# Four neighbouring matrix rows per partition in the expert weight loads

## The chip, the cores and the metric

One core of one Trainium2 chip runs the kernel. The metric is device time in microseconds (us) of one execution: 1223.33 us is the median of three executions before the change (1222.9 to 1224.2).

## The reference, cut to what matters

The kernel computes one layer of a decoder for 256 tokens of width 1024, in float32: three token mixers whose gated sum is added to x, then a feed-forward part with 32 experts of which each token uses four, then a last normalisation. The change lies in the feed-forward part:

```python
def expert_block(args):
    xb, e = args
    gu = xb @ w_gu[e] + b_gu[e]                    # w_gu[e]: 1024 x 2048
    g = jnp.minimum(gu[:, :D_EXPERT], SWIGLU_LIMIT)
    lin = jnp.clip(gu[:, D_EXPERT:], -SWIGLU_LIMIT, SWIGLU_LIMIT)
    glu = g * jax.nn.sigmoid(SWIGLU_ALPHA * g)
    return ((lin + 1.0) * glu) @ w_down[e] + b_down[e]   # w_down[e]: 1024 x 1024
```

An expert's w_gu is 8 MiB and its w_down 4 MiB, 384 MiB over the 32 experts. Each is used once per execution with these inputs (the kernel can make further passes when an expert gets more than 64 tokens; the traced execution made one).

## The kernel before

The program is written out by hand for each engine; engines meet by semaphores alone. Up to about 300 us the mixers run. Their weight pieces go through the same memory that the experts use later.

**Where weights stand.** `ring` has 16 slots of 8 KB per partition (L140), two experts' w_gu: 8 chunks each, chunk c holding 128 rows of the matrix, experts with even numbers in slots 8 to 15, odd ones in slots 0 to 7. `dring` has 4 slots of 8 KB per partition (L141), one expert's w_down, two chunks of 128 rows a slot.

**Loads.** All weight loads are issued by SyncE (SP), in the order of its program. `up_pair` (L337) loads two neighbouring slots of `ring` in one transfer of 2 MiB: partition p gets matrix rows 2p and 2p + 1 of a block of 256 rows, which lie side by side in the source, so one run of 16 KB for each of 128 partitions. `down_piece` (L348) loads one slot of `dring` in the same way, 1 MiB in 128 runs of 8 KB. `expert_up` (L342) issues an expert's four pairs, each after a wait on `pieces_used` until both chunks that stood in the two slots have been used; `expert_down` (L352) issues four pieces, each after a wait on `downs_used` for its slot.

**Order.** While the mixers end (L360 to L376), the w_gu of experts 0 and 1 and the w_down of expert 0 are issued as slots come free. Then a loop (L379) issues, in each of 11 turns, w_gu of an even expert, w_down of the one before it, w_gu of the next, w_down of the even one: w_gu runs two experts ahead of TensorE, w_down one. The last eight experts go in order, w_gu and then w_down of each (L387 to L392); between the two stands w_down of expert 23 alone. A wait of SP holds back everything issued behind it.

**Work on an expert.** TensorE's loop (L1242) takes four experts a turn. For each: 64 matmuls with the expert's tokens (64 slots) against w_gu (L1256), each pair of chunks after a wait on that slot's semaphore; the gather of a later expert's tokens (L1220), adding the expert before into the sum (L1178), transposing the hidden values (L1276); then 32 matmuls against w_down (L1292), each slot after its own wait. DVE and ACT apply limits, sigmoid and product in between.

**Order of rows.** Since partition p holds rows 2p and 2p + 1, whatever multiplies the weights has to be in the same order. ACT writes the tokens `h2` so that even and odd rows are apart (L568), POOL loads the normalisation's gains in that order (`g_pairs`, L419), and DVE reads every second element of `hid` and `sg` when it writes their product to `g_sb` (L957).

Of the kernel before, what the change touches and what calls it, by code (L numbers as in the profile page):

```python
# [18 lines left out]
P = 128  # L19
# [6 lines left out]
E = 32  # L26
# [8 lines left out]
KC = D // P  # L35
TT = S // P
SLOTS = 64
# [77 lines left out]
def build(nc, a, out, scratch, ctx):  # L115
# [109 lines left out]
    hidT = region_r[:, 3072:3584]  # L225
    in_pairs = "p (j q c) -> p j c q"
    hid_pairs = hid.rearrange(in_pairs, j=2, c=2)
    sg_pairs = sg.rearrange(in_pairs, j=2, c=2)
    hid_even_odd = g_sb.rearrange("p (j c q) -> p j c q", j=2, c=2)

# [6 lines left out]
    w_slot = region_r[:, 6132:6133]  # L237
    g_pairs = region_r[:, 6140:6148]
    unused = region_r[:, 3584:3584 + TT * P]
# [15 lines left out]
    def sem(name):  # L255
        return ctx.enter_context(nc.semaphore(name))
# [5 lines left out]
    x_again_in, b_gu_in, b_down_in, router_in = sem("x_again_in"), sem("b_gu_in"), sem("b_down_in"), sem("router_in")  # L262
    final_gain_in, out_done, g_pairs_in = sem("final_gain_in"), sem("out_done"), sem("g_pairs_in")
    piece_in = [sem(f"piece_in{n}") for n in range(RING)]
# [37 lines left out]
    def _(sp):  # L302
# [33 lines left out]

        def up_pair(expert, slot, m):  # L337
            sp.dma_start(ring[:, slot:slot + 2, :].rearrange("p k n -> p (k n)"),  # L338
                         a["w_gu"][0, bass.ds(expert, 1), m * 256:(m + 1) * 256, :]
                         .rearrange("e (p k) n -> p (e k n)", k=2)).then_inc(piece_in[slot], 16)  # L340

        def expert_up(expert, slot0, uses):  # L342

            for m in range(KC // 2):
                sp.wait_ge(pieces_used, uses + 2 * m + 1)
                up_pair(expert, slot0 + 2 * m, m)

        def down_piece(expert, j):  # L348
            sp.dma_start(dring[:, j, :], a["w_down"][0, bass.ds(expert, 1), j * 256:(j + 1) * 256, :]
                         .rearrange("e (p c) n -> p (e c n)", c=2)).then_inc(down_in[j], 16)  # L350

        def expert_down(expert, uses):  # L352

            for j in range(DRING):
                sp.wait_ge(downs_used, uses + j)
                down_piece(expert, j)

        for n in range(MIX_RING):  # L360
            used = N_MIX - MIX_RING + 1 + n
            sp.wait_ge(pieces_used, used)
            if n < MIX_RING - 8 and n % 2:
                up_pair(0, 8 + n - 1, n // 2)
            elif n % 2:
                up_pair(1, n - (MIX_RING - 8) - 1, (n - (MIX_RING - 8)) // 2)
            if used == N_PROJ + 12:
                down_piece(0, 2)
            if used == N_PROJ + 17:
                down_piece(0, 0)  # L370
                down_piece(0, 1)
            if used == N_MIX - 1:
                up_pair(0, 14, 3)
            if used == N_MIX:
                up_pair(0, 12, 2)
        down_piece(0, 3)  # L376
        sp.wait_ge(passes_ready, 1)
        more = sp.value_load(more_i32[0:1, 0:1], min_val=0, max_val=PASSES - 1)
        with sp.Fori(0, more * (E // 2) + (E // 2 - 1 - IN_ORDER)) as i:  # L379
            expert_up((i * 2 + 2) % E, 8, i * 16 + (N_MIX - RING + 17))  # L380
            expert_down((i * 2 + 1) % E, i * 8 + 1)
            expert_up((i * 2 + 3) % E, 0, i * 16 + (N_MIX - RING + 25))
            expert_down((i * 2 + 2) % E, i * 8 + 5)
# [3 lines left out]
        expert_down(e0 - 1, downs + DRING * (e0 - 1))  # L387
        with sp.Fori(0, IN_ORDER) as i:
            for u in range(2):
                e = i * 2 + (e0 + u)  # L390
                expert_up(e, 8 * (1 - u), ups + e * KC)
                expert_down(e, downs + e * DRING)  # L392

        sp.wait_ge(pieces_used, more * (KC * E) + (KC * (E - 1) + N_MIX))
# [9 lines left out]
    def _(pool):  # L404
# [13 lines left out]
        pool.dma_start(b_rt, a["b_router"].broadcast_to([P, E])).then_inc(router_in, 16)  # L418
        pool.dma_start(g_pairs.rearrange("p (m k) -> p m k", k=2),  # L419
                       bass.AP(a["rows"].tensor, 16 * P, [[2, P], [256, 4], [1, 2]])).then_inc(g_pairs_in, 16)  # L420


    @block.scalar
    def _(act):
# [142 lines left out]
        for t in range(TT):  # L567
            act.activation(h2[:, t, :].rearrange("p (m k q) -> p m k q", m=4, k=2),  # L568
                           x2[:, t, :].rearrange("p (m q k) -> p m k q", m=4, k=2),
                           ACT.Copy, scale=norm[:, 2, 6 + t:7 + t]).then_inc(h2_sb, 1)  # L570
# [34 lines left out]
    def _(dve):  # L605
# [288 lines left out]
        def gathered_half(ps, n, half):  # L894

            dve.tensor_tensor(xg[n][:, 4 * half:4 * half + 4, :], ps[:, :].rearrange("p (c s) -> p c s", c=4),  # L896
                              g_pairs[:, 4 * half:4 * half + 4].unsqueeze(2).broadcast_to([P, 4, 2 * SLOTS]), ALU.mult)\
                .then_inc(xg_sb, 1)
# [34 lines left out]
        bias_selector(0)  # L933
        dve.wait_ge(g_pairs_in, 16)
        dve.wait_ge(gathered, 1)
# [7 lines left out]
        with dve.Fori(0, more * (E // 4) + E // 4) as i:  # L943
            for u in range(4):
# [11 lines left out]
                dve.wait_ge(sig_ready, s + 1)  # L956
                dve.tensor_tensor(hid_even_odd, hid_pairs, sg_pairs, ALU.mult).then_inc(hid_ready, 1)  # L957
                dve.wait_ge(w_slot_ready, s + 1)
# [31 lines left out]
    def _(pe):  # L990
# [250 lines left out]
        more = pe.value_load(more_i32[0:1, 0:1], min_val=0, max_val=PASSES - 1)  # L1241
        with pe.Fori(0, more * (E // 4) + E // 4) as i:  # L1242
            for u in range(4):
                s = i * 4 + u
                slot0 = 8 if u % 2 == 0 else 0

                pe.wait_ge(up_read, s + 1)
                bias_rows(0)
                for c in range(KC):
                    if u % 2 == 0 and c % 4 == 0:  # L1250
                        pe.wait_ge(xg_sb, s + 1 + c // 4)
                    if c % 2 == 0:
                        pe.wait_ge(piece_in[slot0 + c], i * 32 + 16 * (u // 2) + 16 * (loads_before(slot0 + c) + 1))
                    for k, ps in enumerate((gate_ps, lin_ps)):
                        for half in range(2):
                            last = mm(ps[64 * half:64 * half + 64, :], xg[u // 2][:, c, 64 * (u % 2):64 * (u % 2) + 64],  # L1256
                                      ring[:, slot0 + c, k * F + half * 512:k * F + half * 512 + 512],
                                      start=False, stop=(c == KC - 1))
# [27 lines left out]
                for c in range(KC):  # L1286
                    if c % 2 == 0:
                        pe.wait_ge(down_in[c // 2], (s + 1) * 16)
                    lhsT = hidT[:, (c % 4) * P + 64 * (c // 4):(c % 4) * P + 64 * (c // 4) + 64]
                    for half in range(2):  # L1290
# [3 lines left out]
                    if c % 2:  # L1294
                        last.then_inc(downs_used, 1)

        pe.wait_ge(b_down_in, 16)
# [43 lines left out]
```

## Time and profile before

| | |
|---|---|
| median of three executions | 1223.33 us |
| span of the profiled execution, first to last instruction | 1221.0 us |
| busy: TensorE matmul, its weight loads | 91%, 48% of the span |
| busy: VectorE (DVE), ScalarE (ACT) | 32%, 22% |
| moved by DMA | 452.06 MB in 74642 packets, mean 370 GB/s |
| w_gu transfers | 128 of 2048 KB, 29.6 us from issue to landing (median) |
| w_down transfers | 128 of 1024 KB, 27.2 us |

The page gives no other time of the profiled execution than its span; the median of the timed executions lies 2.3 us above it. The time from issue to landing holds the wait in the queue behind transfers issued before. The slices of a row are 1/40 of the span each, 30.5 us; a digit is tenths of busy time. PE is TensorE, PEld its weight load, SP the engine that issues the loads, SPq its queue of instructions.

### The profile page before, as it was taken

Reading aid. Unit: us, or ns where it says so; the run is one execution under the profiler, and the core shown is the slowest. Engines: PE = TensorE matmul, PEld = TensorE weight load, DVE = VectorE, ACT = ScalarE, POOL = GpSimd, SP = SyncE. Lnnn points to the kernel's source line nnn. Section 1 sums busy time; section 2 is a strip of 40 time slices with the busy share of each in tenths; the row PEclk is TensorE's granted clock in tenths of the full one; section 3 lists DMA queues with packets and bytes.
Section 4 is the critical chain, followed back from the end, with each engine's and each line's share of the span. In section 5 each row is a group of like instructions: output and inputs, shape, how many; then the busy total and the mean of one; then the engine's idle time right before and its main releaser. Section 6 shows DMA issues by size and latency. Waiting matters only on the chain.

```text
span 1221.0 us, 15367 instructions
## 1 busy us (share of the span) xinstructions
PE 1116.0 (91%) x6083; PEld 581.7 (48%) x6083; DVE 387.3 (32%) x716; ACT 263.7 (22%) x403; POOL 9.0 (1%) x11
## 2 busy tenths in 40 slices
PE   5999999998999988888888898898888899988886
PEld 4999999995343333333333333333333333333332
DVE  6657655574122212212121212122222222221213
ACT  5334475443011111111111111111111111111112
POOL 2000000000000000000000000000000000000000
PEclk8999999999999999999999999999999999999998
DMA  7984354667999999999999999999999999999994
GB/s 263 346 271 158 120 165 161 235 234 309 428 425 425 426 428 426 426 427 427 426 427 426 427 426 426 427 427 426 425 426 425 428 426 425 428 426 425 428 424 189
DMA packets 74642, 452.06 MB, mean 370 GB/s; under 512 B 5058, under 2 KB 36023, under 8 KB 41847
## 3 DMA queue, kind: packets, MB, share of 16 engines
q1 hardware_dynamic: 74055, 449.94, 90.3%
q0 software_dynamic: 560, 1.74, 0.5%
q8 instruction: 20, 0.33, 0.1%
q14 instruction: 7, 0.06, 0.0%
HBM read 450.60 MB, written 1.06 MB: 370 GB/s over the span
## 4 chain that ended last, share of the span: by engine, by line
DMA 50%; PE 43%; DVE 4%; SPq 1%; issue 1%; ACT 0%; DVEq 0%; ACTq 0%
DMA dring<-in_w_down_dram 40%; PE bank L1001 19%; PE bank L1256 10%; DMA ring<-in_w_gu_dram 9%; PE bank L1292 9%; SPq L338 1%; DVE region_r L954 1%; DVE region_r L957 1%; DVE region_r L950 1%; PE bank L1276 1%; DVE region_r L951 1%; PE bank L1226 1%; PE bank L1178 1%; DVE memT_low L645 0%; PE bank L1065 0%
## 5 line engine op out<-in xcount | busy, mean ns | idle before, releaser
L1256 PE MATMUL bank<-ring,region_x 128*64 128x512 f32 x2048 | 449.6, 595 | 14.4 <-DMA ring<-in_w_gu_dram 14.4
L1292 PE MATMUL bank<-dring,region_r 128*64 128x512 f32 x1024 | 241.2, 608 | 55.3 <-DMA dring<-in_w_down_dram 54.4
L1256 PEld LDWEIGHTS bank<-ring,region_x 128*64 128x64 f32 x2048 | 143.0, 137 | 300.6 <-issue 273.6
L1292 PEld LDWEIGHTS bank<-dring,region_r 128*64 128x64 f32 x1024 | 67.9, 138 | 214.4 <-DMA dring<-in_w_down_dram 109.1
L950 DVE TENSOR_SCALAR region_r<-bank 128x512 f32<-128x512 f32 x32 | 22.1, 692 | 371.3 <-PE bank L1256 371.3
L968 DVE SCALAR_TENSOR_TENSOR y_parts<-bank,region_r,y_parts 64x512 fp32r<-64x512 f32 x32 | 23.8, 744 | 338.1 <-ACT y_parts L589 338.1
L580 ACT ACTIVATE region_r<-region_r 128x512 f32<-128x512 f32 x32 | 20.1, 629 | 436.3 <-DVE region_r L950 436.3
L1001 PE MATMUL bank<-hT_high,w_high 128*128 128x256 f32 x384 | 111.0, 289 | 0.0
L1001 PE MATMUL bank<-hT_low,w_high 128*128 128x256 f32 x384 | 108.8, 283 | 0.0
L1001 PE MATMUL bank<-hT_high,w_low 128*128 128x256 f32 x384 | 108.8, 283 | 0.0
L655 DVE TENSOR_TENSOR w_low<-ring,w_high 128x2048 fp32r<-128x2048 f32 x39 | 89.2, 2290 | 55.4 <-ACT w_high L443 55.1
L443 ACT ACTIVATE w_high<-ring 128x2048 fp32r<-128x2048 f32 x40 | 76.4, 1911 | 73.2 <-PE bank L1001 71.2
L588 ACT ACTIVATE y_parts<-bank,region_r 64x512 fp32r<-64x512 f32 x32 | 21.8, 682 | 300.1 <-PE bank L1292 300.1
L1001 PEld LDWEIGHTS bank<-hT_high,w_high 128*128 128x128 f32 x384 | 73.7, 192 | 2.0 <-issue 1.7
L1001 PEld LDWEIGHTS bank<-hT_low,w_high 128*128 128x128 f32 x384 | 73.7, 192 | 0.5 <-issue 0.5
L1001 PEld LDWEIGHTS bank<-hT_high,w_low 128*128 128x128 f32 x384 | 73.7, 192 | 0.0
L1220 PE MATMUL bank<-region_r,region_h 128*128 128x128 f32 x544 | 66.2, 276 | 1.4 <-DVE region_r L890 1.4
L1220 PEld LDWEIGHTS bank<-region_r,region_h 128*128 128x128 f32 x544 | 63.4, 192 | 1.5 <-issue 1.5
L1178 PE MATMUL bank<-y_parts,scaT 128*128 128x512 f32 x132 | 47.6, 444 | 0.0
L585 ACT ACTIVATE region_r<-bank 128x512 f32<-128x512 f32 x32 | 19.1, 598 | 55.0 <-PE bank L1276 55.0
L1226 PE MATMUL bank<-b_parts,sel 128*128 128x512 f32 x65 | 29.2, 449 | 1.3 <-DVE region_x L896 0.7
L1276 PE MATMUL bank<-consts,region_r 128*128 128x128 f32 x128 | 21.0, 287 | 9.6 <-DVE region_r L957 9.6
(230 smaller groups left out, 909.1 us busy)
## 6 DMA issues: line engine op xcount, KB each, us to landing
ring<-in_w_gu_dram SPq DMA_DIRECT2D x128, 2048.0 KB, 29.6
dring<-in_w_down_dram SPq DMA_DIRECT2D x128, 1024.0 KB, 27.2
ring<-in_w_in_dram SPq DMA_DIRECT2D x26, 1024.0 KB, 9.6
ring<-in_w_mem_kv_dram SPq DMA_DIRECT2D x4, 1024.0 KB, 11.7
ring<-in_w_out_dram SPq DMA_DIRECT2D x4, 1024.0 KB, 4.8
ring<-in_w_br_conv_dram SPq DMA_DIRECT2D x2, 1024.0 KB, 5.0
ring<-in_w_br_att_dram SPq DMA_DIRECT2D x2, 1024.0 KB, 6.1
ring<-in_w_br_xatt_dram SPq DMA_DIRECT2D x2, 1024.0 KB, 5.2
```

What stands on the lines that cost most here:

```text
L443: act.activation(w_high[p % 3][:, :], ring[:, q, :], ACT.Copy).then_inc(w_high_ready, 1)
L588: act.activation(y_parts[0:64, 0:512], y_ps[0:64, :], ACT.Copy, scale=w_slot[0:64, :])
L655: dve.tensor_tensor(w_low[q][:, :], ring[:, q, :], w_high[p % 3][:, :].bitcast(fp32), ALU.subtract)\
L950: dve.tensor_scalar(g_sb, gate_ps[:, :], LIMIT, None, ALU.min).then_inc(g_ready, 1)
L968: dve.scalar_tensor_tensor(y_parts[64:128, 0:512], y_ps[0:64, :], w_slot[0:64, :], y_parts[0:64, 0:512].bitcast(fp32), ALU.mult, ALU.subtract)
L1001: ins = mm(dst, lhsT[l][at_l], rhs[r][at_r], start=first and n == 0, stop=last and n == 2)
L1178: last = mm(acc[t][half][:, :], scaT[n][:, t, :], y_parts[:, half * 512:half * 512 + 512], start=False, stop=stop)
L1220: last = mm(ps[:, c * P:(c + 1) * P], h2[:, t, at:at + P], gat[:, t, :], start=(t == 0), stop=(t == TT - 1))
L1226: mm((gate_ps, lin_ps)[k][:, :], sel[:, :], b_parts[:, k * 512:k * 512 + 512], start=True, stop=False)
L1256: last = mm(ps[64 * half:64 * half + 64, :], xg[u // 2][:, c, 64 * (u % 2):64 * (u % 2) + 64], ring[:, slot0 + c, k * F + half * 512:k * F ...
L1276: last = transpose(gate_ps[:, c * P:(c + 1) * P], g_sb[:, c * P:(c + 1) * P], ident)
L1292: last = mm(y_ps[64 * half:64 * half + 64, :], lhsT, dring[:, c // 2, at:at + 512], start=(c == 0), stop=(c == KC - 1))
```

## The change

Four neighbouring rows of a weight matrix now stand in one partition instead of two: rows 4p to 4p + 3 of a block of 512. An expert's w_gu is loaded in two transfers of 4 MiB (runs of 32 KB), its w_down in two of 2 MiB (runs of 16 KB). Each waits until all four chunks, or both slots, have been used. Smaller transfers within the new order of rows are kept at the edges: experts 0, 1, 2 and 31 load w_gu in pairs (runs of 16 KB), experts 0 and 31 load w_down by single slots (runs of 8 KB). TensorE waits once for a half, and at the edges for the small transfers; its last four experts are written out behind the loop, as the waits differ there. h2, the gains and the product into g_sb follow the new order with steps of four.

```diff
-        def up_pair(expert, slot, m):
-            sp.dma_start(ring[:, slot:slot + 2, :].rearrange("p k n -> p (k n)"),
-                         a["w_gu"][0, bass.ds(expert, 1), m * 256:(m + 1) * 256, :]
-                         .rearrange("e (p k) n -> p (e k n)", k=2)).then_inc(piece_in[slot], 16)
...
-            for m in range(KC // 2):
-                sp.wait_ge(pieces_used, uses + 2 * m + 1)
-                up_pair(expert, slot0 + 2 * m, m)
...
-            for j in range(DRING):
-                sp.wait_ge(downs_used, uses + j)
-                down_piece(expert, j)
+        def up_chunks(expert, slot, c, n):
+
+            m, k = c // 4, c % 4
+            sp.dma_start(ring[:, slot:slot + n, :].rearrange("p k n -> p (k n)"),
+                         a["w_gu"][0, bass.ds(expert, 1), m * 512:(m + 1) * 512, :]
+                         .rearrange("e (p k) n -> p (e k n)", k=4)[:, k * PIECE:(k + n) * PIECE]).then_inc(piece_in[slot], 16)
+
+        def expert_up(expert, slot0, uses, n=4):
+
+            for c in range(0, KC, n):
+                sp.wait_ge(pieces_used, uses + c + n - 1)
+                up_chunks(expert, slot0 + c, c, n)
+
+        def down_slots(expert, j, n):
+
+            m, k = j // 2, j % 2
+            sp.dma_start(dring[:, j:j + n, :].rearrange("p k n -> p (k n)"),
+                         a["w_down"][0, bass.ds(expert, 1), m * 512:(m + 1) * 512, :]
+                         .rearrange("e (p k) n -> p (e k n)", k=4)[:, k * PIECE:(k + n) * PIECE]).then_inc(down_in[j], 16)
+
+        def expert_down(expert, uses, n=2):
+
+            for j in range(0, DRING, n):
+                sp.wait_ge(downs_used, uses + j + n - 1)
+                down_slots(expert, j, n)
...
-        with sp.Fori(0, more * (E // 2) + (E // 2 - 1 - IN_ORDER)) as i:
+        expert_up(2, 8, N_MIX - RING + 17, 2)
+        expert_down(1, 1)
+        expert_up(3, 0, N_MIX - RING + 25)
+        expert_down(2, 5)
+        with sp.Fori(1, more * (E // 2) + (E // 2 - 1 - IN_ORDER)) as i:
...
-        with sp.Fori(0, IN_ORDER) as i:
+        with sp.Fori(0, IN_ORDER - 1) as i:
...
+        expert_up(E - 2, 8, ups + (E - 2) * KC)
+        expert_down(E - 2, downs + (E - 2) * DRING)
+        expert_up(E - 1, 0, ups + (E - 1) * KC, 2)
+        expert_down(E - 1, downs + (E - 1) * DRING, 1)
...
-            act.activation(h2[:, t, :].rearrange("p (m k q) -> p m k q", m=4, k=2),
-                           x2[:, t, :].rearrange("p (m q k) -> p m k q", m=4, k=2),
+            act.activation(h2[:, t, :].rearrange("p (m k q) -> p m k q", m=2, k=4),
+                           x2[:, t, :].rearrange("p (m q k) -> p m k q", m=2, k=4),
...
-                dve.tensor_tensor(hid_even_odd, hid_pairs, sg_pairs, ALU.mult).then_inc(hid_ready, 1)
+                dve.tensor_tensor(hid_by_row, hid_fours, sg_fours, ALU.mult).then_inc(hid_ready, 1)
...
-                    if c % 2 == 0:
+                    if c % 4 == 0:
                         pe.wait_ge(piece_in[slot0 + c], i * 32 + 16 * (u // 2) + 16 * (loads_before(slot0 + c) + 1))
+                    elif c % 2 == 0 and (u < 3 or last_one):
+                        pe.wait_ge(piece_in[slot0 + c], 16 * (loads_before(slot0 + c) + 1 + u // 2))
...
-                    if c % 2 == 0:
+                    if c % 4 == 0:
                         pe.wait_ge(down_in[c // 2], (s + 1) * 16)
+                    elif c % 2 == 0:
+                        pe.wait_ge(down_in[c // 2], 32 if last_one else 16)
...
+        with pe.Fori(0, more * (E // 4) + (E // 4 - 1)) as i:
+            four_experts(i, False)
+        four_experts(more * (E // 4) + (E // 4 - 1), True)
```

## Rows read from the trace of the kernel before

**Rows 1.** Page, busy time of engines and 40 slices of the span.
```profile
PE 1116.0 (91%) x6083; PEld 581.7 (48%) x6083; DVE 387.3 (32%) x716; ACT 263.7 (22%) x403; POOL 9.0 (1%) x11
...
GB/s 263 346 271 158 120 165 161 235 234 309 428 425 425 426 428 426 426 427 427 426 427 426 427 426 426 427 427 426 425 426 425 428 426 425 428 426 425 428 424 189
```

**Rows 2.** Page, the chain that ended last, by line, share of span.
```profile
DMA dring<-in_w_down_dram 40%; PE bank L1001 19%; PE bank L1256 10%; DMA ring<-in_w_gu_dram 9%; PE bank L1292 9%; SPq L338 1%; DVE region_r L954 1%; DVE region_r L957 1%; DVE region_r L950 1%; PE bank L1276 1%; DVE region_r L951 1%; PE bank L1226 1%; PE bank L1178 1%; DVE memT_low L645 0%; PE bank L1065 0%
```

**Rows 3.** DMA queues, 400 to 1200 us: packets, MB, share of 16 engines.
```profile
q1 hardware_dynamic: 31465, 340.87, 100.9%
q14 instruction: 1, 0.01, 0.0%
```

**Rows 4.** Chain in order of time: start us, us, what; 574 to 957 us.
```profile
574.53 27.36 DMA dring<-in_w_down_dram
...
928.72 27.36 DMA dring<-in_w_down_dram
```

**Rows 5.** Timeline of TensorE from the gather on: start, us, line, tiles, count, idle.
```profile
292.43 3.81 PE L1220 MATMUL bank<-region_r,region_h 128*128 128x128 f32 x32 [1.42 <-DVE region_r L890]
...
298.63 13.95 PE L1256 MATMUL bank<-ring,region_x 128*64 128x512 f32 x64
...
316.92 7.09 PE L1292 MATMUL bank<-dring,region_r 128*64 128x512 f32 x32
...
324.38 5.80 PE L1256 MATMUL bank<-ring,region_x 128*64 128x512 f32 x26
```

**Rows 6.** Timeline of TensorE, w_down of two experts.
```profile
712.55 7.06 PE L1292 MATMUL bank<-dring,region_r 128*64 128x512 f32 x24 [1.54 <-DMA dring<-in_w_down_dram]
720.01 1.94 PE L1292 MATMUL bank<-dring,region_r 128*64 128x512 f32 x8 [0.40 <-DMA dring<-in_w_down_dram]
...
742.08 1.94 PE L1292 MATMUL bank<-dring,region_r 128*64 128x512 f32 x8 [1.53 <-DMA dring<-in_w_down_dram]
...
749.52 1.94 PE L1292 MATMUL bank<-dring,region_r 128*64 128x512 f32 x8 [0.55 <-DMA dring<-in_w_down_dram]
```

**Rows 7.** Timeline of TensorE, last two pairs of expert 31's w_gu.
```profile
1187.33 3.65 PE L1256 MATMUL bank<-ring,region_x 128*64 128x512 f32 x16 [1.24 <-DMA ring<-in_w_gu_dram]
1192.22 3.65 PE L1256 MATMUL bank<-ring,region_x 128*64 128x512 f32 x16 [1.24 <-DMA ring<-in_w_gu_dram]
```

**Rows 8.** DMA packets and queue, 400.1 to 402.2 us, then 660 to 955 us.
```profile
q1 hardware_dynamic: 55, 0.90, 100.7%
...
DMA packets 11534, 125.66 MB, mean 426 GB/s; under 512 B 1280, under 2 KB 1280, under 8 KB 1280
...
q1 hardware_dynamic: 11534, 125.66, 100.8%
```

**Rows 9.** DMA in 40 slices of 0.25 us, 298 to 308 us.
```profile
GB/s 33 33 0 33 98 33 0 0 0 0 0 0 0 0 0 0 0 0 0 0 0 0 524 197 0 262 262 131 328 393 197 590 393 524 393 262 655 262 590 328
```

**Rows 10.** Timeline of SP, 300 to 330 us: issues of w_gu, expert 2.
```profile
302.56 10.53 SPq L338 DMA_DIRECT2D ring<-in_w_gu_dram  x4
```

**Rows 11.** DMA issues, 302 to 303 us: KB, us to landing.
```profile
ring<-in_w_gu_dram SPq DMA_DIRECT2D x1, 2048.0 KB, 7.7
```

**Rows 12.** Timeline of SP, 925 to 1040 us: issues of w_gu, expert 24.
```profile
958.97 2.09 SPq L338 DMA_DIRECT2D ring<-in_w_gu_dram  x4
```

**Rows 13.** Timeline of TensorE, last slot of expert 22's w_down.
```profile
956.12 1.94 PE L1292 MATMUL bank<-dring,region_r 128*64 128x512 f32 x8 [0.54 <-DMA dring<-in_w_down_dram]
```

**Rows 14.** DMA queues, 305 to 400 us: packets, MB, share.
```profile
q8 instruction: 3, 0.05, 0.2%
```

**Rows 15.** DMA issues, 312.5 to 314 us.
```profile
ring<-in_w_gu_dram SPq DMA_DIRECT2D x1, 2048.0 KB, 13.3
```

**Rows 16.** Lines of DVE and ACT: ns min/median/max, first and last start us, form.
```profile
L954 DVE SCALAR_TENSOR_TENSOR region_r<-region_r x32: 691/693/694, 314.0 to 1197.3; 128x512 f32<-128x512 f32 x32
...
L957 DVE TENSOR_TENSOR region_r<-region_r x32: 691/691/695, 314.8 to 1198.0; 128x512 f32<-128x512 f32 x32
...
L568 ACT ACTIVATE region_h<-region_x,norm x2: 1196/1202/1207, 288.9 to 290.0; 128x1024 f32<-128x1024 f32 x2
```

More of the change, by code:

```diff
@@ L225, in build @@
     hidT = region_r[:, 3072:3584]
[L226 to L229, printed above, removed]
+    in_fours = "p (q k) -> p k q"
+    hid_fours = hid.rearrange(in_fours, k=4)
+    sg_fours = sg.rearrange(in_fours, k=4)
+    hid_by_row = g_sb.rearrange("p (k q) -> p k q", k=4)
     x2T = region_r[:, 0:2048].rearrange("p (c t) -> p c t", c=KC)
@@ L237, in build @@
     w_slot = region_r[:, 6132:6133]
-    g_pairs = region_r[:, 6140:6148]
+    g_fours = region_r[:, 6140:6148]
     unused = region_r[:, 3584:3584 + TT * P]
@@ L262, in build @@
     x_again_in, b_gu_in, b_down_in, router_in = sem("x_again_in"), sem("b_gu_in"), sem("b_down_in"), sem("router_in")
-    final_gain_in, out_done, g_pairs_in = sem("final_gain_in"), sem("out_done"), sem("g_pairs_in")
+    final_gain_in, out_done, g_fours_in = sem("final_gain_in"), sem("out_done"), sem("g_fours_in")
     piece_in = [sem(f"piece_in{n}") for n in range(RING)]
@@ L335, in _ @@
         sp.dma_start(x_again, a["x"][0].rearrange("(t p) d -> p t d", p=P)).then_inc(x_again_in, 16)
-        def up_pair(expert, slot, m):
-            sp.dma_start(ring[:, slot:slot + 2, :].rearrange("p k n -> p (k n)"),
-                         a["w_gu"][0, bass.ds(expert, 1), m * 256:(m + 1) * 256, :]
-                         .rearrange("e (p k) n -> p (e k n)", k=2)).then_inc(piece_in[slot], 16)
-        def expert_up(expert, slot0, uses):
-            for m in range(KC // 2):
-                sp.wait_ge(pieces_used, uses + 2 * m + 1)
-                up_pair(expert, slot0 + 2 * m, m)
[L348 to L352, printed above, removed]
-            for j in range(DRING):
-                sp.wait_ge(downs_used, uses + j)
-                down_piece(expert, j)
+        def up_chunks(expert, slot, c, n):
[16 more added lines that the diff above has]
+                down_slots(expert, j, n)
         for n in range(MIX_RING):
@@ L363, in _ @@
             if n < MIX_RING - 8 and n % 2:
-                up_pair(0, 8 + n - 1, n // 2)
+                up_chunks(0, 8 + n - 1, n - 1, 2)
             elif n % 2:
-                up_pair(1, n - (MIX_RING - 8) - 1, (n - (MIX_RING - 8)) // 2)
+                up_chunks(1, n - (MIX_RING - 8) - 1, n - (MIX_RING - 8) - 1, 2)
             if used == N_PROJ + 12:
-                down_piece(0, 2)
+                down_slots(0, 2, 1)
             if used == N_PROJ + 17:
-                down_piece(0, 0)
-                down_piece(0, 1)
+                down_slots(0, 0, 1)
+                down_slots(0, 1, 1)
             if used == N_MIX - 1:
-                up_pair(0, 14, 3)
+                up_chunks(0, 14, 6, 2)
             if used == N_MIX:
-                up_pair(0, 12, 2)
-        down_piece(0, 3)
+                up_chunks(0, 12, 4, 2)
+        down_slots(0, 3, 1)
         sp.wait_ge(passes_ready, 1)
         more = sp.value_load(more_i32[0:1, 0:1], min_val=0, max_val=PASSES - 1)
-        with sp.Fori(0, more * (E // 2) + (E // 2 - 1 - IN_ORDER)) as i:
+        expert_up(2, 8, N_MIX - RING + 17, 2)
[3 more added lines that the diff above has]
+        with sp.Fori(1, more * (E // 2) + (E // 2 - 1 - IN_ORDER)) as i:
             expert_up((i * 2 + 2) % E, 8, i * 16 + (N_MIX - RING + 17))
@@ L418, in _ @@
         pool.dma_start(b_rt, a["b_router"].broadcast_to([P, E])).then_inc(router_in, 16)
-        pool.dma_start(g_pairs.rearrange("p (m k) -> p m k", k=2),
-                       bass.AP(a["rows"].tensor, 16 * P, [[2, P], [256, 4], [1, 2]])).then_inc(g_pairs_in, 16)
+        pool.dma_start(g_fours.rearrange("p (m k) -> p m k", k=4),
+                       bass.AP(a["rows"].tensor, 16 * P, [[4, P], [512, 2], [1, 4]])).then_inc(g_fours_in, 16)
     @block.scalar
@@ L896, in gathered_half @@
             dve.tensor_tensor(xg[n][:, 4 * half:4 * half + 4, :], ps[:, :].rearrange("p (c s) -> p c s", c=4),
-                              g_pairs[:, 4 * half:4 * half + 4].unsqueeze(2).broadcast_to([P, 4, 2 * SLOTS]), ALU.mult)\
+                              g_fours[:, 4 * half:4 * half + 4].unsqueeze(2).broadcast_to([P, 4, 2 * SLOTS]), ALU.mult)\
                 .then_inc(xg_sb, 1)
@@ L933, in _ @@
         bias_selector(0)
-        dve.wait_ge(g_pairs_in, 16)
+        dve.wait_ge(g_fours_in, 16)
         dve.wait_ge(gathered, 1)
@@ L1241, in _, with four_experts @@
         more = pe.value_load(more_i32[0:1, 0:1], min_val=0, max_val=PASSES - 1)
-        with pe.Fori(0, more * (E // 4) + E // 4) as i:
+        def four_experts(i, last_four):
             for u in range(4):
@@ L1245, in _ @@
                 slot0 = 8 if u % 2 == 0 else 0
+                last_one = last_four and u == 3
                 pe.wait_ge(up_read, s + 1)
```

## The prediction

> **What bounds the kernel now.** I read the page's share of each engine and its slices first. TensorE counts as busy for 91% of the span, which would make it the bound, but the row of bytes moved is flat: 424 to 428 GB/s in every slice from 305 us to 1190 us [rows 1]. A rate that doesn't change while the kernel passes through loops, waits and experts is a limit. The chain that ended last says the same: 40% of the span is transfers of w_down and 9% of w_gu, more than any engine's line [rows 2]. Between 400 and 1200 us the sixteen DMA engines are at 100.9% with nothing beside the kernel's own queue but one small packet [rows 3]. The reader should see there a queue that is never empty.
>
> In the steady part the chain repeats one step: a piece of w_down lands, TensorE uses it, its slot is loaded again and lands 27.36 us later. From 574.53 to 928.72 that is 12 experts, so 29.516 us each [rows 4]; 12 MiB in that time are 426 GB/s. TensorE alone would need less: before its waits begin, expert 0's first matmul is at 298.63 and expert 1's at 324.38, so 25.75 us [rows 5]. The difference shows as waits: 1.5 us before the first slot of w_down and 0.4 to 0.6 before the others [rows 6]. So a change here is worth what it does to the bytes per us of the queue, as long as the queue stays full and TensorE keeps its 3.8 us of slack per expert.
>
> **What a run costs.** Every row of the trace can be used to split a transfer into bytes and a fixed part per run. A 1 MiB piece of w_down (8 KB runs) lands 2.48 us after the one before it: 742.08 to 749.52 is three pieces, 7.44 us; 712.55 to 720.01 is 7.46 [rows 6]. So 2.480 to 2.487. A 2 MiB pair of w_gu (16 KB runs) takes 1192.22 - 1187.33 = 4.89 us [rows 7], and 29.516 / 4 - 2.480 gives at most 4.899. Both have 128 runs, 8 on each of 16 engines. Twice the first less the second, 2 x 2.483 - 4.894 = 0.072 us, is what 8 runs and a completion cost beyond their bytes: 9 ns a run. The ends are 0.061 and 0.084.
>
> A second look goes by packets. Where only w_gu moves, 55 packets take 100.7% of 16 x 2.1 us: 615 ns for 16 KB. Over ten experts 11534 packets, 1280 of them tiny, take 100.8% of 16 x 295 us; 125.66 MB over 10254 packets makes 5085 of 16 KB and 5169 of 8 KB, and the latter come to 315 ns [rows 8]. 2 x 315 - 615 = 15 ns a run. The shares above 100% show that packets of an engine overlap a little, so I take 9 ns and keep 15 as the far end.
>
> **The change part by part.** *Longer runs.* A 4 MiB transfer of w_gu has the runs of one 2 MiB pair with twice the bytes; it replaces two pairs and saves 0.072 us, so an expert's w_gu saves 0.145. A 2 MiB transfer of w_down replaces two pieces: again 2 x 0.072 = 0.145 per expert. Experts 3 to 30 load w_gu so (28), experts 1 to 30 w_down (30); experts 0, 1, 2 and 31 keep the old sizes at one end or both. 58 x 0.145 = 8.4 us less, with ends 58 x 0.122 = 7.1 and 58 x 0.168 = 9.7, far end 58 x 0.24 = 13.9 by the packets. The steady period becomes 29.516 - 0.29 = 29.23 us. A run of 32 KB doesn't occur in this trace; the nearest is 16 KB, and I continue its line.
>
> *Later release.* A half of an expert's w_gu is now asked for when four chunks are free instead of two (3.5 us later, a chunk being 13.95 / 8 = 1.74), a half of w_down when two slots are free (1.8 later). This costs only where the queue runs dry. Steady: between the landing of one expert's second w_down half and the start of the next expert's second half lie 8 MiB of w_gu and a half, 24.5 us of queue; TensorE gives the half free 3.55 us after it landed. With the start and landing times below, some 18 us to spare; free.
>
> At the start the queue is empty: no packet starts between 299.5 us and 303.5 [rows 9], which is 0.94 us after the issue at 302.56 [rows 10]; that transfer lands 7.7 us after its issue [rows 11], so some 1.9 us lie between its last packet and its landing. Expert 2's w_gu (4 x 4.89, still in pairs) keeps the engines busy to 323.1, expert 1's w_down to 333.0. The first half of w_down is asked for at 316.92 + 3.55 [rows 5], there at 321.4: 1.7 us early. Expert 3's first half of w_gu is free at 324.38 + 7.0, there at 332.3: 0.7 early. Afterwards TensorE, at 25.75 us, runs ahead of the queue by 3.5 us an expert. Free, but barely.
>
> At one place it is not. Where the loop gives way to the in-order loads (four w_gu transfers of expert 24 issued in 2.09 us from 958.97 on [rows 12]), w_down of expert 23 is the only thing that can follow w_down of 22. The last slot of 22 landed just before 956.12 [rows 13], its packets ended 1.9 earlier, 954.2. With halves the first lands at 951.2, TensorE needs 3.55 us, the issue 0.94: 955.7. The engines idle 1.5 us once (0 to 2).
>
> *Small edits.* POOL's gain table comes at the same place of its queue, in 256 runs of 16 bytes for 512 of 8; SP issues 116 transfers fewer and TensorE has fewer waits. All of it lies beside the queue: 0.
>
> *The tail* keeps pairs and single slots, so the work behind the last pair (1192.22) stays. Expert 30 in halves leaves TensorE at expert 31's last pair about when it lands: before, it waited 1.2 us there. No cost.
>
> *Last four experts written out.* TensorE's instructions for them are fetched anew. On the first pass through the loop three code packets came among the data between 305 and 400 us [rows 14], none later [rows 3]. They weren't free: the first pair of expert 2 landed 7.7 us after its issue, at 310.26; the fourth, issued some 0.3 us before the four end at 313.09 [rows 10], took 13.3 [rows 15]: 326.1, where 310.26 + 3 x 4.89 = 324.93. One engine carried 16 KB more, and a transfer lands with its slowest engine. Four new packets cost between nothing and 4 x 0.6 us (a 16 KB run each, all on one engine); I take 0.7.
>
> *Steps of four.* The product into g_sb reads every second element and takes 691 ns, as the one beside it with plain reads (693) [rows 16]. I take no change. If steps of four doubled it, the 0.69 us hides in TensorE's slack in the steady part and counts once in the tail. The h2 copies (2 x 1.20 us, ready 1.2 us before the gather at 292.43 [rows 5, 16]) would count 1.2 if doubled, before the queue starts. Below nothing isn't possible: neither is waited for now except once in the tail. 0, end 1.9. By the Trainium skill (SBUF — State Buffer, Door 1: The DMA port swizzle), consecutive accesses to one 16-byte line are free and each new line costs; four fp32 fill a line, so steps of four take a new line for each element, where steps of two get two from each. The 691 ns agrees for steps of two; by the rule the sum would go towards 1219.0.
>
> **Sum.** 1221.0 - 8.4 + 1.5 + 0.7 = 1214.8 us of span. The median of the runs, 1223.33, is 2.3 longer than the profiled span; I carry that: **1217.1 us**. Best of its own ends: 1221.0 + 2.3 - 9.7 = 1213.6 (1209.4 with the packets' 15 ns); worst: -7.1 + 2 + 2.4 + 1.9, 1222.5.
>
> **Rivals.** *Runs are cut at 16 KB.* No run above 16 KB stands in the trace. If the engines get 32 KB as two of 16, w_gu gains nothing and only w_down does: 30 x 0.145 = 4.4, less the same 2.2: 1221.1 us. For it: nothing but the absence of a longer run. Against it: 8 KB and 16 KB runs came as one packet each.
>
> *The queue runs dry at every expert*, as at the one place above: coarser slots come free too late, 1.5 us x 28 experts = 42 us, 1259 us. It decides from the point where a half comes free less than 2.8 us before its turn. Against it the 27.36 us that a piece now queues [rows 4]; for it only the thin margins of the start.
>
> *Longer strides slow the memory.* Neighbouring partitions now read 32 KB apart. Each percent on w_gu's bytes costs 28 x 19.6 x 0.01 = 5.5 us; from 1.1% on the change loses. At 2% it is 1217.1 + 11 = 1228 us. Against it: w_gu at 16 KB and w_down at 8 KB fit one line in bytes with a fixed part. The Trainium skill (DMA: Bandwidth & Descriptors, Latency and other measured facts) reports that row pitches at large powers of two lose rate, 207 of 214 GB/s at 512 KiB; that 3% would make it some 1233 us. No run here has such a pitch, and the doubling from 8 to 16 KB cost nothing.
>
> **How the numbers follow.** The forecast 0.72, cut runs 0.12, slower memory 0.10, dry queue 0.06. A measurement tells 0.2%, about 2.4 us, from no change: faster is below 1220.9, slower above 1225.8. Faster: nearly all of the first and a third of the second, 0.73; slower: the last two but a quarter of the memory case, 0.13; the rest, 0.14, is the same. The range goes from the packets' side of the gain, 1211, to beyond the cut runs, 1222; outside lie the two slow cases and the first one's thin ends.
>
> **What would show it.** Issues: w_gu 72, w_down 68, and about 16700 packets fewer (128 runs and 16 completions for each of 116 transfers saved); with cut runs only some 9500 fewer. The steady chain of w_down halves at 29.23 us, the flat rate at 430 to 431 GB/s. TensorE's waits on w_down fewer and longer, about 2 us before the first half and 1.3 before the second. A gap of 1 to 2 us in the DMA row at about 949 us. A code packet for each of the last experts. It is wrong if the rate stays at 426 with fewer packets, or if zeros appear in the DMA row at each expert.

## The result, and the profile after

The changed kernel takes 1222.06 us (median of 14 executions, 1219.5 to 1223.7), the kernel before 1223.84 in executions on the same chips (14, 1222.9 to 1225.1). The ratio is 0.9984, interval 0.9976 to 0.9992: faster by 1.8 us, where 6.7 less than the same 1223.8 were forecast. The profiled execution has a span of 1219.8 us for 1221.0 before.

The flat row moved up. Page of the changed kernel, bytes in 40 slices, packets, and the largest issues (line, count, KB, us to landing):

```profile
GB/s 262 351 265 149 129 158 171 222 241 303 402 431 430 431 431 432 430 432 430 430 431 430 430 430 430 430 430 430 431 431 430 377 430 431 430 429 429 430 425 185
DMA packets 57942, 452.13 MB, mean 371 GB/s; under 512 B 3202, under 2 KB 34167, under 8 KB 39991
...
ring<-in_w_gu_dram SPq DMA_DIRECT2D x56, 4096.0 KB, 27.6
dring<-in_w_down_dram SPq DMA_DIRECT2D x60, 2048.0 KB, 24.4
ring<-in_w_gu_dram SPq DMA_DIRECT2D x16, 2048.0 KB, 9.4
...
dring<-in_w_down_dram SPq DMA_DIRECT2D x8, 1024.0 KB, 16.1
```

Each number of the row is one of 40 equal slices of the span. Most stand at 429 to 432 where they stood at 424 to 428 [rows 1], with 16700 packets fewer. It has two dents that the row before hasn't: 402 in the slice from 305 us on, where the start is later, and 377 in the one from 945 on, at the change of order. The steady step is as forecast; timeline of TensorE, two experts, w_down in halves, to be read against [rows 6]:

```profile
713.76 3.65 PE L1311 MATMUL bank<-dring,region_r 128*64 128x512 f32 x16 [1.64 <-DMA dring<-in_w_down_dram]
718.65 3.65 PE L1311 MATMUL bank<-dring,region_r 128*64 128x512 f32 x16 [1.24 <-DMA dring<-in_w_down_dram]
742.98 3.65 PE L1311 MATMUL bank<-dring,region_r 128*64 128x512 f32 x16 [1.69 <-DMA dring<-in_w_down_dram]
747.87 3.65 PE L1311 MATMUL bank<-dring,region_r 128*64 128x512 f32 x16 [1.24 <-DMA dring<-in_w_down_dram]
```

742.98 - 713.76 = 29.22 us an expert, for 29.516 before [rows 4]; TensorE waits twice, for 1.2 to 1.7 us. So the gain of 0.29 us an expert is there; over the 58 matrices that come in longer runs it makes the 8.4 us of the forecast. Most of it was given back in three places, each of which the trace shows.

*The start.* Timeline of TensorE, the gather and expert 0; then ACT's copies into h2 and DVE's product (ns min/median/max), against [rows 5, 16]:

```profile
293.97 5.47 PE L1233 MATMUL bank<-region_r,region_h 128*128 128x128 f32 x32 [2.04 <-ACT region_h L581]
301.82 1.51 PE L1273 MATMUL bank<-ring,region_x 128*64 128x512 f32 x6
```

```profile
L581 ACT ACTIVATE region_h<-region_x,norm x2: 2109/2118/2127, 289.8 to 291.8; 128x1024 f32<-128x1024 f32 x2
```

```profile
L970 DVE TENSOR_TENSOR region_r<-region_r x32: 1060/1070/1093, 317.9 to 1196.5; 128x512 f32<-128x512 f32 x32
```

The copies take 2.12 us for 1.20, the product 1.07 for 0.69. TensorE now waits for h2, 2.04 us where it waited 1.42 for the gather matrices, and the gather (the matmuls that pick an expert's tokens out of h2) takes 5.47 us instead of 3.81. The granted clock is the share of TensorE's full clock that the chip lets through; it has two levels, 1.00 (2.4 GHz) and 0.50 (1.2 GHz). It is at 1.00 from 293.9 to 295.1 us and at 0.50 from 295.2 to 298.5. Over the stretch below the mean is 0.63 (the third number from the end; behind it DMA share and GB/s):

```profile
294.00:298.40 4.40, 4.40 (x25) 4.40 (x26) 3.02 (x17) 0.00 (x0) 0.00 (x0) 0.63 0.82 348
```

All of that lies before the first load of expert 2 can be asked for, now at 305.51 us for 302.56 [rows 10]. During the gather the DMA engines still bring what was asked for before (share 0.82 in that row); from 298.0 to 306.4 us no packet of the loads starts, where before it was from 299.5 to 303.5 [rows 9]. The longer wait and the longer gather make 0.6 + 1.7 = 2.3 us; another 0.9 of the 3.2 between 298.63 [rows 5] and 301.82 came earlier, from the mixers, which this change doesn't touch.

*The change of order.* DMA of the changed kernel in 40 slices of half a us, 944 to 964 us, and its total:

```profile
GB/s 328 459 426 492 459 328 393 459 492 426 426 328 98 98 98 0 0 0 0 426 33 164 360 393 459 360 426 459 524 360 328 426 459 524 393 459 360 426 459 524
DMA packets 464, 6.82 MB, mean 341 GB/s; under 512 B 48, under 2 KB 48, under 8 KB 48
```

The queue ran dry, as forecast, but the row, which counts a packet where it starts, doesn't fall and rise at once: it goes down over 1.5 us and comes back over another 1.5. 6.82 MB in 20 us are 1.78 less than 430 GB/s would bring: 4.1 us for 1.5 forecast. Such a sum is good to about half a us, as 20 us of the steady part bring 421 to 441 GB/s; from 946 to 966 us it is 351 GB/s, 3.7 us. In two kernels below with the same loads (w_strided and warm) the mean of 946 to 966 us is 361 and 369 GB/s, 3.2 and 2.8 us. Here expert 22's w_down was also used partly at the lower clock (0.66 from 946 to 951 us), and the next load was asked for at 952.70, there at 950.66 and 950.39.

*The tail.* Timeline of TensorE from the last half of expert 30's w_gu on:

```profile
1161.15 7.09 PE L1273 MATMUL bank<-ring,region_x 128*64 128x512 f32 x32 [1.44 <-DMA ring<-in_w_gu_dram]
...
1180.41 13.95 PE L1273 MATMUL bank<-ring,region_x 128*64 128x512 f32 x64
```

Expert 31's 64 matmuls run without one wait. Before, each of its last two pairs was waited for [rows 7]. The end no longer hangs on the last pair but on the 4 MiB that landed some 30 us earlier. The cost of it is small in this trace. The last pair, issued at 1154.16, lands 36.3 us later at 1190.4:

```profile
1152.73 1.79 SPq L340 DMA_DIRECT2D ring<-in_w_gu_dram  x4
...
ring<-in_w_gu_dram SPq DMA_DIRECT2D x1, 2048.0 KB, 36.3
```

From there to the end of the span it is 29.3 us, for 28.8 before (landed at 1192.2, just ahead of its use [rows 7]).

### The profile page after: what moved, and what is told of

Same layout as the page of the kernel before. It is cut to its first block, busy times and chain, and to the rows that moved or that the text cites. A ratio compares the mean times of both kernels' runs of the same rounds, so it can differ in the third digit from the quotient of the medians.

```text
span 1219.8 us, 14846 instructions
## 1 busy us (share of the span) xinstructions
PE 1116.4 (92%) x6083; PEld 590.1 (48%) x6083; DVE 399.5 (33%) x716; ACT 265.9 (22%) x403; POOL 9.0 (1%) x11
## 4 chain that ended last, share of the span: by engine, by line
PE 49%; DMA 44%; DVE 4%; ACT 1%; issue 1%; SPq 1%; DVEq 0%; ACTq 0%
DMA dring<-in_w_down_dram 35%; PE bank L1014 19%; PE bank L1311 13%; PE bank L1273 12%; DMA ring<-in_w_gu_dram 9%; DVE region_r L970 1%; DVE region_r L967 1%; DVE region_r L963 1%; PE bank L1293 1%; DVE region_r L964 1%; PE bank L1239 1%; PE bank L1191 1%; PE bank L1021 0%; DVE memT_low L658 0%; PE bank L1233 0%
## 5 line engine op out<-in xcount | busy, mean ns | idle before, releaser
L1311 PE MATMUL bank<-dring,region_r 128*64 128x512 f32 x1024 | 237.4, 613 | 45.2 <-DMA dring<-in_w_down_dram 44.2
L1311 PEld LDWEIGHTS bank<-dring,region_r 128*64 128x64 f32 x1024 | 72.2, 141 | 196.2 <-issue 129.7
L970 DVE TENSOR_TENSOR region_r<-region_r 128x512 f32<-128x512 f32 x32 | 34.3, 1073 | 1.1
```

Of the source, the lines that this page charges most:

```text
L970: dve.tensor_tensor(hid_by_row, hid_fours, sg_fours, ALU.mult).then_inc(hid_ready, 1)
L1311: last = mm(y_ps[64 * half:64 * half + 64, :], lhsT, dring[:, c // 2, at:at + 512], start=(c == 0), stop=(c == KC - 1))
```

## The experiments

**Is it the run or the transfer?** The changed kernel with the same transfers, those of 4 MiB in two runs of 16 KB a partition instead of one of 32:

```diff
+            if n == 4:
+                sp.dma_start(ring[:, slot:slot + 4, :].rearrange("p (b k) n -> p b (k n)", b=2),
+                             a["w_gu"][0, bass.ds(expert, 1), m * 512:(m + 1) * 512, :]
+                             .rearrange("e (b p k) n -> p (e b) (k n)", b=2, k=2)).then_inc(piece_in[slot], 16)
+                return
```

> The changed kernel, with its 4 MiB transfers of w_gu in runs of 16 KB (two blocks of 256 rows, two rows a partition), same number of transfers, same waits. Rows then stand in another order than the tokens, so the expert outputs are other numbers. Theory (a run costs 9 ns beyond its bytes, whatever transfer it is in): a 4 MiB transfer lands in 9.78 us instead of 9.71, the period is 29.37 us instead of 29.23, and the time 28 x 0.14 = 3.9 us above the changed kernel, some 1226 us. Rival (what was saved is a cost per transfer, such as its completion): 9.71 us, 29.23 and 1222.

Measured 1226.42 us, 4.4 above the changed kernel; ratio to before 1.0022 (1.0013 to 1.0031). Its steady step, timeline of TensorE:

```profile
715.54 3.65 PE L1316 MATMUL bank<-dring,region_r 128*64 128x512 f32 x16 [1.69 <-DMA dring<-in_w_down_dram]
...
744.91 3.65 PE L1316 MATMUL bank<-dring,region_r 128*64 128x512 f32 x16 [1.83 <-DMA dring<-in_w_down_dram]
```

744.91 - 715.54 = 29.37 us, to the last digit what a cost per run asks for. The rival, a cost per transfer, falls. It also shows that the change has costs beside its gain: with half the gain taken away the kernel is slower than before.

**Writing in steps instead of reading** (w_strided). The changed kernel reads in steps of four where it reorders; here it reads in plain order and writes in steps.

```diff
-            act.activation(h2[:, t, :].rearrange("p (m k q) -> p m k q", m=2, k=4),
-                           x2[:, t, :].rearrange("p (m q k) -> p m k q", m=2, k=4),
+            act.activation(h2[:, t, :].rearrange("p (m k q) -> p m q k", m=2, k=4),
+                           x2[:, t, :].rearrange("p (m q k) -> p m q k", m=2, k=4),
...
-    in_fours = "p (q k) -> p k q"
+    in_fours = "p (q k) -> p q k"
...
```

(and g_sb's view in the same way)

> The changed kernel, with h2 and the product into g_sb read in plain order and written in steps (128 elements apart), so that no operand is read in steps of four. Theory (the steps of four read in 2.12 us where steps of two took 1.20, TensorE waits longer for h2 and comes back at the lower clock): h2 copies back at 1.1 to 1.3 us, gather back at 3.8 us, engines restart some 2 us earlier, product back at 0.69 us (0.4 in the tail): about 2.5 us less than the changed kernel, some 1219.5 us. Rival (the later start is the mixers' own scatter and the steps don't matter): copies stay near 2.1 or the time stays at 1222. If writing in steps costs as much as reading, the copies stay at 2 us and this undoes nothing.

It undoes next to nothing in the operations, 2.04 us for 2.12 and 1.05 for 1.07; ACT's copies and DVE's product of this kernel:

```profile
L581 ACT ACTIVATE region_h<-region_x,norm x2: 2017/2040/2064, 289.4 to 291.2; 128x1024 f32<-128x1024 f32 x2
...
L970 DVE TENSOR_TENSOR region_r<-region_r x32: 1042/1046/1053, 317.3 to 1196.9; 128x512 f32<-128x512 f32 x32
```

The span is the same 1219.8 us. The median of its six executions, 1220.88, lies 1.2 below the changed kernel's; the trace shows no reason, and the ranges overlap (1218.6 to 1221.8 and 1219.5 to 1223.7).

**h2 alone.** The kernel before with h2 in steps of four:

```diff
-            act.activation(h2[:, t, :].rearrange("p (m k q) -> p m k q", m=4, k=2),
-                           x2[:, t, :].rearrange("p (m q k) -> p m k q", m=4, k=2),
+            act.activation(h2[:, t, :].rearrange("p (m k q) -> p m k q", m=2, k=4),
+                           x2[:, t, :].rearrange("p (m q k) -> p m k q", m=2, k=4),
```

> The kernel before, with h2 alone read in steps of four (its columns then stand in another order than the weight rows, so the expert outputs are other numbers). Theory (the later start is h2's steps): the two copies take 2.1 us each instead of 1.2, TensorE waits some 2 us for them instead of 1.4 for the gather matrices, comes back at half the granted clock, and the gather takes 5.4 us instead of 3.8; the first w_gu of expert 2 is issued some 2.2 us later behind the gather's start of before, and the time is 2 to 2.5 us above the kernel before, 1226.2 us. Rival (the copies are hidden, as the prediction had it, and the changed kernel started late by the mixers' scatter): 1224 us.

Measured 1225.72 for 1224.41 before in the same runs, ratio 1.0011 (1.0002 to 1.0020): 1.3 us, 0.2 to 2.4. Its trace has the copies at 2.11 us and the gather as the changed kernel has it:

```profile
293.96 5.47 PE L1220 MATMUL bank<-region_r,region_h 128*128 128x128 f32 x32 [2.03 <-ACT region_h L568]
301.81 1.51 PE L1256 MATMUL bank<-ring,region_x 128*64 128x512 f32 x6
```

So the step is the cause of the wait. In time it is worth some 1.3 us, less than the 2.3 us of the trace, which the interval does not exclude; the next one gives a possible reason.

**The product alone.** The kernel before with hid and sg read in steps of four.

```diff
-    in_pairs = "p (j q c) -> p j c q"
-    hid_pairs = hid.rearrange(in_pairs, j=2, c=2)
...
+    in_pairs = "p (q c) -> p c q"
+    hid_pairs = hid.rearrange(in_pairs, c=4)
...
```

(and the views of sg and g_sb in the same way)

> The kernel before, with the product into g_sb alone read in steps of four (the hidden values then stand in another order than w_down's rows, so the expert outputs are other numbers). Theory (0.38 us an expert longer, hidden in TensorE's slack while the queue bounds, on the path once in the tail): product 1.07 us, period 29.52 us as before, time 0.4 us above the kernel before, 1224.6 us. Rival (the longer product costs in every expert where TensorE has no wait, at the start and around 960 to 1060 us): 2 us or more above.

1224.34 for 1223.99, ratio 1.0005 (0.9996 to 1.0014): 0.35 us, as the theory has it, and not told from nothing. Its trace holds a surprise in the gather:

```profile
293.10 5.44 PE L1220 MATMUL bank<-region_r,region_h 128*128 128x128 f32 x32 [1.42 <-DVE region_r L890]
```

Here h2 is as before and the wait is the old 1.42 us, and yet the gather ran at the lower clock (granted 0.66 from 293.2 to 298.2). So the kernel before may pay this too in some executions, and the profile that the prediction was read from was one in which it didn't. Over all the profiles, the clock fell there in the six with a wait of 1.8 to 2.05 us, in one of three with 1.42, and in none of the three in which matmuls filled the wait (the next experiment, and the last kernels).

**Filling the wait** (warm). The changed kernel with four matmuls more, whose result nothing uses.

```diff
+        for _ in range(4):
+            mm(bank[7][:, :], ident, x2[:, 0, 0:512], start=True, stop=True)
         pe.wait_ge(h2_sb, TT)
```

> The changed kernel, with four matmuls 128x512 more on TensorE into an unused bank while it waits for h2; their result is used by nothing. Theory (of the later start 1.7 us is the lower clock behind the wait): granted clock 1.0 through the gather, gather 3.8 us instead of 5.5, about 1.6 us less than the changed kernel, 1220.4 us. Rival (the lower clock has another cause than this wait): clock and gather as in the changed kernel, 1222 us.

1221.23 us, ratio 0.9969 (0.9959 to 0.9980). Timeline of TensorE:

```profile
291.07 3.68 PE L1242 MATMUL bank<-region_x,consts 128*128 128x512 f32 x8
294.59 3.73 PE L1233 MATMUL bank<-region_r,region_h 128*128 128x128 f32 x32
```

The gather is back at 3.7 us and at full clock, but the four took 3.68 and held it back themselves. So with the wait filled the clock doesn't fall. In time the gain is 0.8 us of the 1.6 expected, and the ranges overlap (1219.9 to 1222.5 and 1219.5 to 1223.7).

**Expert 24's first half ahead of expert 23's w_down** (up24).

```diff
+        sp.wait_ge(pieces_used, ups + e0 * KC + 3)
+        up_chunks(e0, 8, 0, 4)
         expert_down(e0 - 1, downs + DRING * (e0 - 1))
+        sp.wait_ge(pieces_used, ups + e0 * KC + 7)
+        up_chunks(e0, 12, 4, 4)
...
```

> The changed kernel, with the first half of expert 24's w_gu issued ahead of expert 23's w_down, so that the queue holds 4 MiB where it ran dry at about 951 us. Theory (the queue ran dry there, 3.3 us lost in the landings): no gap in the DMA row near 950, first half of expert 23's w_down lands 9.7 + 4.9 us behind the last of expert 22, and the kernel is 3.3 us shorter than the changed one, some 1218.8 us. Rival (the gap is made good later, because TensorE bounds the in-order part): the gap goes and the time stays at 1222.

1220.44 us (1220.0 to 1220.7), 1.6 below the changed kernel; ratio 0.9965 (0.9953 to 0.9977). Its DMA row between 930 and 975 us has no slice under 320 GB/s. Half of what was expected came. From the first load of expert 2 to the landing of the last pair of w_gu it is 882.3 us (306.16 to 1188.4) for 884.9 in the changed kernel, 2.7 less; but 30.3 us lie behind that landing, 1.0 more. The tail:

```profile
1159.08 8.51 PE L1280 MATMUL bank<-ring,region_x 128*64 128x512 f32 x32 [2.73 <-DMA ring<-in_w_gu_dram]
...
1179.75 13.95 PE L1280 MATMUL bank<-ring,region_x 128*64 128x512 f32 x64
```

TensorE waits 2.73 us for expert 30's second half, needs 8.51 us for 32 matmuls instead of 7.09 (granted clock 0.50 from 1158.6 to 1162.0), and has no further wait for w_gu until the end.

**Expert 30's second half in pairs** (tail30), on top of up24:

```diff
-        expert_up(E - 2, 8, ups + (E - 2) * KC)
+        sp.wait_ge(pieces_used, ups + (E - 2) * KC + 3)
+        up_chunks(E - 2, 8, 0, 4)
+        for c in (4, 6):
+            sp.wait_ge(pieces_used, ups + (E - 2) * KC + c + 1)
+            up_chunks(E - 2, 8 + c, c, 2)
...
```

(and TensorE's waits for these pairs)

> The kernel up24, with the second half of expert 30's w_gu in two pairs. In up24 TensorE takes up expert 30's second half 2.7 us after it ran dry, at the lower clock, and then works through experts 30 and 31 without another wait for w_gu: the end hangs on that landing, 30.3 us lie behind the landing of expert 31's last pair where before there were 28.8. Theory (the tail's cost is the 4 MiB landing of expert 30): TensorE waits for expert 31's last pair again, 29.2 us lie behind it, 1.1 us less than up24, 1219.3 us. Rival (the tail is longer by the slower product and the code alone): 1220.4.

1217.94 us, ratio 0.9952 (0.9938 to 0.9966): 2.5 below up24, more than the 1.1 expected. Not all of it is the tail. Its profiled execution is 2.9 shorter than that of up24, and 1.35 of that is an earlier first load of expert 2 (304.81 for 306.16), the scatter of the mixers; two of its five executions took 1219.9 and 1220.0. What the tail gives is 1.6: the last pair is waited for again, and 1215.8 - 1187.15 = 28.7 us lie behind it, as before (1221.0 - 1192.22 = 28.8, [rows 7]), for the 30.3 of up24:

```profile
1175.57 10.52 PE L1285 MATMUL bank<-ring,region_x 128*64 128x512 f32 x48
1187.15 3.65 PE L1285 MATMUL bank<-ring,region_x 128*64 128x512 f32 x16 [1.06 <-DMA ring<-in_w_gu_dram]
```

**All three**, with four matmuls in the wait and then with two.

> All three together: expert 24's first half ahead, expert 30's second half in pairs, four matmuls more during the wait for h2. If the losses add up: 1222.1 - 1.6 - 1.1 - 1.6 = 1217.8 us, some 6 us less than the kernel before. If they share a cause (the lower clock), less: 1219.

> Expert 24's first half ahead, expert 30's second half in pairs, and two matmuls more during the wait for h2 instead of four (four took 3.7 us and held the gather back by 1.3). Theory (the lower clock behind the wait is 1.6 us of the start): the gather starts when h2 is there, takes 3.8 us at full clock, and the kernel is 1.1 to 1.6 us below tail30, some 1216.6 us. Rival (the start's loss is h2's copies alone, 0.6 us, and the clock gives back nothing that the queue feels): 1218.

With four 1218.99 us, no better than without; the profile shows the same late gather as in the kernel with four alone. With two 1217.50 us, ratio 0.9945 (0.9932 to 0.9959), the best measured, 6.5 us below its kernel before. Timeline of TensorE:

```profile
290.94 1.96 PE L1253 MATMUL bank<-region_x,consts 128*128 128x512 f32 x4
293.16 3.84 PE L1244 MATMUL bank<-region_r,region_h 128*128 128x128 f32 x32 [0.25 <-ACT region_h L592]
```

The gather is at 3.84 us and full clock. Against tail30 the gain is 0.4 us in the medians, where 1.1 to 1.6 were expected. Each of the two lies 6.5 us below the kernel before on its own chip (1224.41 and 1223.99), so what the full clock gives in time is not settled.

**The written-out experts alone**, on the kernel before: the loop body as a function, called for the last four experts behind a loop one turn shorter.

```diff
-        with pe.Fori(0, more * (E // 4) + E // 4) as i:
+        def four_experts(i):
...
+        with pe.Fori(0, more * (E // 4) + (E // 4 - 1)) as i:
+            four_experts(i)
+        four_experts(more * (E // 4) + (E // 4 - 1))
```

> The kernel before, with nothing but TensorE's last four experts written out behind the loop. Theory: four code packets between 1090 and 1205 us, single landings late by 0 to 1.1 us each, in sum 0.9 to 1.3 us more than before (1224.8 us). The prediction had 0.7 for it. Rival (written-out code costs TensorE itself, and is the main loss): waits on nothing visible in the last four experts and 3 us or more.

1224.30 for 1224.06, ratio 0.9999 (0.9990 to 1.0008): nothing that can be told. DMA queues of its trace, 1085 to 1210 us:

```profile
q1 hardware_dynamic: 4734, 49.91, 95.1%
q8 instruction: 5, 0.08, 0.3%
```

The five code packets are there, and TensorE's waits for the pairs among them (1.24, 1.25, 0.62) are as elsewhere. Neither the theory's 0.9 to 1.3 us nor the rival's 3 came. In the changed kernel the waits for second halves of w_gu from 1070 us on are 2.64, 2.04, 2.63 and 1.44 us. The second and the fourth of these landings had a code packet beside them, the first and the third had none, so the trace doesn't show that larger transfers make the packets dearer; whether they do stays open.

## Why the prediction missed

The forecast was 1214.8 us of span; the profiled execution has 1219.8. Its 5.0 us too many fall into three parts. The first load of expert 2 is asked for at 305.51 us for 302.56 [rows 10]: 2.95 later, where no delay was forecast; 0.9 of it is the mixers. From there to the landing of expert 31's last pair it is 884.9 us for 889.6 (302.56 to 1192.2): 4.7 less, where -8.4 + 1.5 + 0.7 = -6.2 was forecast. Behind that landing it is 29.3 for 28.8: 0.5 more, where none was forecast. 2.95 - 4.7 + 0.5 is the -1.2 between the two spans.

*What bounds the kernel* and *what a run costs* held. 9 ns a run, read from 8 KB and 16 KB, holds at 32 KB: two rows of the changed kernel, 640 to 935 us,

```profile
DMA packets 5800, 127.04 MB, mean 431 GB/s; under 512 B 643, under 2 KB 643, under 8 KB 643
...
q1 hardware_dynamic: 5800, 127.04, 100.4%
```

make 2597 packets of 32 KB and 2560 of 16 KB (127.04 MB over the 5157 that aren't tiny); at 615 ns for the latter [rows 8] the former take 1219, 11 less than two of 16. The rival of cut runs falls with that, and with the packet count. The memory didn't slow with the longer stride either: the Trainium skill (DMA: Bandwidth & Descriptors, Latency and other measured facts) tells of a loss at row pitches from 512 KiB on; the pitch here is 32 KB, and no run shows that one.

*Later release, steady and start*: held; no dent at 333 us, none per expert.

*Later release at expert 23*: place right, size wrong, 1.5 us forecast, 2.8 to 4.1 measured by the rate; taking the order back (up24) gave 2.7 in the queue. The estimate took the time from issue to the first packet as if the rate were full from then on. [rows 9] had the answer: after 303.5 us the slices run at 524, 197, 0, 262, 262, 131 before they reach 400. The drain is as gradual (98 GB/s for 1.5 us).

*Steps of four*: the step that failed first of all. "I take no change" put it at nothing, by the row of the steps of two; the copies took 1.76 times as long and the product 1.55 times. The bound in the text, "doubled", was near, and its arithmetic held for the copies: two times 0.92 us longer, less the 1.2 us that they had been ready early, is the 0.6 us of wait that was added. But the price was bounded at 1.9 us from the copies and the tail alone; that a longer wait lets TensorE's clock fall just before the queue starts, 1.7 us more in the trace, stood nowhere. The Trainium skill's rule on 16-byte lines (SBUF — State Buffer, Door 1: The DMA port swizzle) was weighed and set aside. The traces agree with what the prediction read from it: the product in steps of two fp32 takes what a plain operation takes, 0.69 us, and in steps of four 1.07. Writes 128 elements apart cost about as much, 1.05.

*The tail*: put at no cost, with the right arithmetic, that TensorE meets expert 31's last pair "about when it lands". A margin of nothing is not a cost of nothing: what delays TensorE behind expert 30's last landing, such as the longer product (0.38 us in each expert), goes straight to the end. In the changed kernel's trace that is 0.5 us; in up24, where that half was waited for 2.7 us and begun at the lower clock, 1.5. Putting pairs back there took 1.6 off the latter.

*Written-out experts*: 0.7 forecast, 0.2 measured alone, not told from nothing.

The medians of the single edits give about the same sum: h2 1.3, the product 0.35, the written-out experts 0.2, the change of order and the tail together 1222.06 - 1217.94 = 4.1; 6.0 in all, of which 2.2 were forecast. -8.4 + 6.0 is -2.4, measured -1.8. Most of these terms have intervals of a us or more, so the agreement is no finer than that; by the trace the start weighs more (2.3) and the rest less.

## What to carry to other kernels

Where DMA is the bound, the fixed cost of a run can be read from two sizes of transfer, by how far apart they land; here it held at twice the longer run. What a coarser transfer costs is found at the places where the queue starts, changes its order and ends, so walk these with the new sizes and count the slow fall and rise of the rate, not only the idle. A layout that makes transfers better is paid for by whoever reorders the data for it: if that is on the path while the queue is empty, it costs in full.

## What the runs showed of the hardware

TensorE's granted clock went to its lower level behind some waits of 1.4 to 2.7 us in a stretch of otherwise dense work, and at the gather that cost 5.4 us instead of 3.8. Not each such wait has it: between 400 and 1160 us the trace before has 17 waits of 1.4 us or more and two falls of the clock, the changed kernel's 21 and seven. At the gather four matmuls in the wait (two profiles) or two of them, 1.96 us (one profile), kept it up.

An fp32 operation over 512 elements took 0.69 us on DVE with plain reads or reads in steps of two, and 1.07 with reads in steps of four; one over 1024 elements on ACT took 1.20 with steps of two and 2.12 with steps of four.
